# Modulation vectors: eight k-steps over four column groups of the array, with the vectors padded to 32 columns

### What is the reference?

```python
def modulation(cvec, w, b):
    m = jax.nn.silu(cvec) @ w + b
    return [t[:, None, :] for t in jnp.split(m, 6, axis=-1)]

def reference(x, c, ctx, c_ctx, w_mod, b_mod, ...):
    ...
    sh_a, sc_a, ga_a, sh_f, sc_f, ga_f = modulation(c, w_mod[l], b_mod[l])
    csh_a, csc_a, cga_a, csh_f, csc_f, cga_f = modulation(c_ctx[None], w_mod[l], b_mod[l])
    u = modulate(rmsnorm(x, pre_mix_g[l]), sh_a, sc_a)
    uc = modulate(rmsnorm(xc, pre_mix_g[l]), csh_a, csc_a)
    rq, rk, rv, rg, dq, dk, dv, gr, gd = split_cols(u @ w_in[l])
    ...                    # 4 heads of retention, 8 heads of differential attention, gates, w_out
    x = x + ga_a * rmsnorm(mix, post_mix_g[l])
    f = modulate(rmsnorm(x, pre_ffn_g[l]), sh_f, sc_f)
    x = x + ga_f * rmsnorm(peer_ffn(f, ...), post_ffn_g[l])
    return x
```

### Which lines change?

`csil` gets a tile of its own, with 32 columns for each k-step, of which 30 are zero. k-step k of a product goes to column group k % 4, that is to partitions 32g to 32g + 31 of the PSUM bank; the first four steps begin the four groups, the last four add to them. VectorE copies all 128 partitions instead of two. To turn a row, TensorE multiplies by `of_group` (128 x 2, ones where the partition is c or c_ctx of a group) in place of a 2 x 2 identity, which adds the four partial sums. Both kinds of product (512 and 256 columns) are changed.

```diff
--- before.py
+++ after.py
@@ -85,7 +85,8 @@
     d1 = np.arange(M1W, dtype=np.float32)[None, :] - LAG_W - p
     d2 = np.arange(M2W, dtype=np.float32)[None, :] - (TC - P) - p
     dist = np.concatenate([np.maximum(d1, 0), np.maximum(-d1, 0), d2 + TC, T - d2], axis=1)
-    small = np.concatenate([np.eye(P, dtype=np.float32), np.tile(np.arange(16, dtype=np.float32), (P, 1))], axis=1)
+    of_group = (np.arange(P)[:, None] % 32 == np.arange(2)[None, :]).astype(np.float32)
+    small = np.concatenate([np.eye(P, dtype=np.float32), np.tile(np.arange(16, dtype=np.float32), (P, 1)), of_group], axis=1)
     tok = np.arange(T)
     pos = np.stack([tok // GRID_W, tok % GRID_W], axis=1).astype(np.float32)
 
@@ -125,7 +126,8 @@
     work = sb("work", 8 * D)
     tables = sb("tables", 2 * M1W + 3 * M2W + M1W)
     rope_t = sb("rope_t", NT * ROPE_W)
-    small_t = sb("small_t", P + 16)
+    small_t = sb("small_t", P + 18)
+    csil_t = sb("csil", KT * 32)
     vT = sb("vT", NROWS)
     stat = sb("stat", 672)
     ones = sb("ones", P)
@@ -159,11 +161,11 @@
             [ks(half_of("d_hi_1a", "tables", DW, DHALF)[:, :], KT // 2),
              ks(half_of("d_hi_1b", "region_z", 0, DHALF)[:, :], KT // 2)]]
     mod_w = ks(region_z[:, DHALF:DHALF + GW])
-    mod_row = region_z[0:2, DHALF + GW:DHALF + GW + 512]
+    mod_row = region_z[:, DHALF + GW:DHALF + GW + 512]
 
     WC = [r[:, 0:KT * 512].rearrange("p (k n) -> p k n", k=KT)
           for r in (wring[:, UW:UW + KT * 512], wring[:, UW + KT * 512:], region_z, region_u)]
-    ident, iota16 = small_t[:, 0:P], small_t[:, P:P + 16]
+    ident, iota16, of_group = small_t[:, 0:P], small_t[:, P:P + 16], small_t[:, P + 16:P + 18]
     mT = fT = region_u[:, 0:KT * T].rearrange("p (k t) -> p k t", k=KT)
     y_sb = region_y[:, 0:NT * D].rearrange("p (t n) -> p t n", t=NT)
     sg_sb = region_y[:, NT * D:].rearrange("p (t n) -> p t n", t=NT)
@@ -215,12 +217,12 @@
     kTd = [kT, piece(second, TA)]
     v_d = [v_sb[:, :, 0:P], piece(second, NTA * P).rearrange("p (t n) -> p t n", t=NTA)]
 
-    mod_row1 = work[0:2, 2048:4096]
+    mod_row1 = work[:, 2048:4096]
 
     at[0] = 0
     cin = piece(stat, 2 * KT)
     csig = piece(stat, 2 * KT)
-    csil = piece(stat, 2 * KT).rearrange("p (k j) -> p k j", j=2)
+    csil = csil_t[:, :].rearrange("p (k j) -> p k j", j=32)
     eps_t = piece(stat, 1)
     ss, rms, rstd = piece(stat, 8), piece(stat, 8), piece(stat, 8)
     modv = piece(stat, 32).rearrange("p (k j) -> p k j", j=2)
@@ -402,6 +404,13 @@
                 last = pe.matmul(out_ap, src[1][:, k, tile], hi(k), start=False, stop=(k == KT - 1))
             return last
 
+        def vector_product(out_bank, cols, rhs):
+
+            for k in range(KT):
+                g = k % 4
+                last = pe.matmul(out_bank[32 * g:32 * (g + 1), cols], csil[:, k, :], rhs(k), start=(k < 4), stop=(k >= 4))
+            return last
+
         def slot_product(out_ap, t, n, src=(u_hi, u_lo)):
             return product3(out_ap, t, lambda k: slots[n][2][:, k, :], lambda k: slots[n][1][:, k, :], src)
 
@@ -422,12 +431,13 @@
         def turn_mod1(n):
             pe.wait_ge(s("mod1_row"), n + 1)
             for j in range(4):
-                last = pe.transpose(modps[:, n * 4 + j, :], mod_row1[:, (4 * n + j) * P:(4 * n + j + 1) * P], ident[0:2, 0:2])
+                last = pe.matmul(modps[:, n * 4 + j, :], mod_row1[:, (4 * n + j) * P:(4 * n + j + 1) * P], of_group,
+                                 start=True, stop=True)
             last.then_inc(s("mod1_turned"), 1)
 
         for n in range(4):
             pe.wait_ge(s(f"w_mod1_{n}"), 16)
-            product(ps[0:2, 6 + n % 2, :], lambda k: csil[:, k, :], lambda k: WC[n][:, k, :]).then_inc(s("mod1_used"), 1)
+            vector_product(ps[:, 6 + n % 2, :], slice(0, C1), lambda k: WC[n][:, k, :]).then_inc(s("mod1_used"), 1)
             if n >= 1:
                 turn_mod1(n - 1)
         turn_mod1(3)
@@ -499,14 +509,14 @@
 
             pe.wait_ge(s("mod_w"), 32 * h + 16 * u + 16)
             pe.wait_ge(s("d_tfree"), 6 * h + 3 * u + 4)
-            product(ps[0:2, 7 - u, 0:G1], lambda k: csil[:, k, :], lambda k: mod_w[:, k, :])\
+            vector_product(ps[:, 7 - u, :], slice(0, G1), lambda k: mod_w[:, k, :])\
                 .then_inc(s("mod_used"), 1)
 
         def turn_mod(h):
             pe.wait_ge(s("d_row"), 2 * h + 3)
             for j in range(4):
                 pe.matmul(modps[:, bass.ds(h * 4 + 16 + j, 1), :].rearrange("p c j -> p (c j)"),
-                          mod_row[:, j * P:(j + 1) * P], ident[0:2, 0:2], start=True, stop=True)
+                          mod_row[:, j * P:(j + 1) * P], of_group, start=True, stop=True)
 
         def fill(h, b, step):
             for kind, u in FILL[step]:
@@ -1005,8 +1015,10 @@
 
         dve.memset(eps_t, EPS).then_inc(s("eps_set"), 1)
         dve.memset(ones[:, :], 1.0)
+        dve.memset(csil_t[:, :], 0.0)
+        dve.drain()
         dve.wait_ge(s("csig"), 1)
-        tt(csil, cin.rearrange("p (k j) -> p k j", j=2), csig.rearrange("p (k j) -> p k j", j=2), ALU.mult)\
+        tt(csil[:, :, 0:2], cin.rearrange("p (k j) -> p k j", j=2), csig.rearrange("p (k j) -> p k j", j=2), ALU.mult)\
             .then_inc(s("csil_ready"), 1)
 
         dve.wait_ge(s("ld_lam"), 16)
@@ -1051,7 +1063,7 @@
                 dve.wait_ge(s("ret_v_hi"), 1)
                 tt(slots[1][1], slots[1][0], slots[1][2].bitcast(F32), ALU.subtract).then_inc(s("ret_split_1"), 1)
             dve.wait_ge(s("mod1_used"), n + 1)
-            cp(mod_row1[:, n * C1:(n + 1) * C1], ps[0:2, 6 + n % 2, :]).then_inc(s("mod1_row"), 1)
+            cp(mod_row1[:, n * C1:(n + 1) * C1], ps[:, 6 + n % 2, :]).then_inc(s("mod1_row"), 1)
         dve.wait_ge(s("rows_turned"), 1)
         cp(vT[:, :], ps[:, 4, 0:NROWS])
         dve.drain()
@@ -1152,7 +1164,7 @@
                     take(h, u)
                 elif kind == "m":
                     dve.wait_ge(s("mod_used"), 2 * h + u + 1)
-                    cp(mod_row[:, u * G1:(u + 1) * G1], ps[0:2, 7 - u, 0:G1]).then_inc(s("d_row"), 1)
+                    cp(mod_row[:, u * G1:(u + 1) * G1], ps[:, 7 - u, 0:G1]).then_inc(s("d_row"), 1)
 
         def head_d(h, ahead):
             for t in range(NT):
```

### What did one profiled run look like?

How to read it: one execution, slowest core, us unless ns; L and a number is a source line. 1 busy time by engine, 2 the same in 40 slices (tenths; PEclk the granted TensorE clock), 3 DMA queues, 4 the chain that set the end, 5 groups by cost and what they waited for, 6 DMA issues and landing times.

```text
span 2426.7 us, 25311 instructions
## 1 busy us (share of the span) xinstructions
PE 2064.1 (85%) x8729; PEld 1280.0 (53%) x8729; DVE 1420.1 (59%) x3102; ACT 572.9 (24%) x1394; POOL 812.0 (33%) x588
## 2 busy tenths in 40 slices
PE   6888898999997889989889789788797797887786
PEld 2887787777776889744334334333343343332332
DVE  3534433444444734256776776777776767777765
ACT  3211111333332232122122212122221222221213
POOL 1113322111202323113444444434444444444441
PEclk9999999999998999999999999999899999999998
DMA  8101122223212113346999999999999999999996
GB/s 286 36 21 50 53 70 62 75 64 99 66 35 87 57 48 106 122 191 261 421 421 415 421 421 406 421 401 416 421 397 422 422 399 421 409 406 421 421 422 276
DMA packets 168712, 628.94 MB, mean 259 GB/s; under 512 B 10176, under 2 KB 95008, under 8 KB 102944
## 3 DMA queue, kind: packets, MB, share of 16 engines
q0 software_dynamic: 73728, 536.90, 53.5%
q1 hardware_dynamic: 94880, 90.71, 11.7%
HBM read 625.48 MB, written 2.10 MB: 259 GB/s over the span
## 4 chain that ended last, share of the span: by engine, by line
PE 51%; DMA 29%; DVE 12%; ACT 3%; issue 2%; DVEq 2%; POOL 0%; ACTq 0%; SPq 0%
PE ps L393 14%; PE ps L715 12%; DMA work<-in_peer_uv,wring 11%; DMA region_ab<-in_peer_uv,wring 10%; PE ps L400 7%; PE ps L401 7%; PE ps L402 7%; DMA wring<-in_peer_uv,wring 4%; DMA region_u<-in_peer_uv,wring 3%; PE ps L524 2%; DVE work L1353 1%; DVEq L1122 1%; DVE region_ab L1353 1%; DVE work L1123 1%; ACT work L733 1%
## 5 line engine op out<-in xcount | busy, mean ns | idle before, releaser
L1421 POOL DMA_INDIRECT work<-in_peer_uv,wring x188 | 213.3, 1135 | 355.4 <-PE ps L715 269.5
L1353 DVE CUSTOM_DVE_ANT_0 work<-work,region_z 128x1024 f32<-128x1024 f32 x188 | 228.3, 1225 | 129.8 <-DMA work<-in_peer_uv,wring 123.2
L1421 POOL DMA_INDIRECT region_ab<-in_peer_uv,wring x186 | 212.0, 1140 | 261.8 <-PE ps L715 246.6
L1353 DVE CUSTOM_DVE_ANT_0 region_ab<-region_ab,region_z 128x1024 f32<-128x1024 f32 x186 | 226.1, 1225 | 125.6 <-DMA region_ab<-in_peer_uv,wring 118.6
L400 PE MATMUL ps<-w_hi,u_hi 128*128 128x256 f32 x736 | 216.4, 294 | 30.8 <-DVE u_lo L1074 11.8
L715 PE MATMUL ps<-work,wring 128*128 128x512 f32 x380 | 195.0, 665 | 50.7 <-ACT wring L733 50.7
L401 PE MATMUL ps<-w_lo,u_hi 128*128 128x256 f32 x768 | 220.8, 287 | 0.0
L715 PE MATMUL ps<-region_ab,wring 128*128 128x512 f32 x364 | 177.5, 636 | 43.1 <-ACT wring L733 43.0
L402 PE MATMUL ps<-w_hi,u_lo 128*128 128x256 f32 x736 | 211.6, 288 | 0.0
L715 PE MATMUL ps<-region_ab,tables 128*128 128x512 f32 x380 | 178.2, 614 | 35.2 <-ACT tables L733 35.2
L733 ACT ACTIVATE wring<-wring 128x4 f32<-128x4 f32 (+1 forms) x160 | 33.2, 207 | 730.3 <-DVE wring L1353 729.9
(11 more groups left out here) (246 smaller groups left out, 3971.7 us busy)
## 6 DMA issues: line engine op xcount, KB each, us to landing
region_z<-in_w_mod SPq DMA_DIRECT2D x16, 1024.0 KB, 5.5
wring<-in_w_in SPq DMA_DIRECT2D x20, 512.0 KB, 6.7
region_z<-in_w_in SPq DMA_DIRECT2D x8, 1024.0 KB, 5.7
wring<-in_w_q SPq DMA_DIRECT2D x8, 1024.0 KB, 6.3
tables<-in_w_in SPq DMA_DIRECT2D x12, 512.0 KB, 7.6
wring<-in_w_mod SPq DMA_DIRECT2D x2, 2048.0 KB, 20.2
wring<-in_w_in SPq DMA_DIRECT2D x4, 1024.0 KB, 8.7
region_o<-in_w_in SPq DMA_DIRECT2D x4, 1024.0 KB, 5.4
```

The lines of the kernel that those rows point to most:

```text
L1353: dve.tensor_tensor_reduce(rows, rows, f_sb[:, t, :], 1.0, 0.0, ALU.mult, ALU.add, dots[:, b, e:e + 1]).then_inc(s("dots_done"), 1)
L1421: pool.indirect_dma_start(out=slot[i % NSLOTS], out_offset=None, in_=peer_uv[:, :], in_offset=bass.IndirectOffsetOnAxis(ap=idxs[:, n % NT, ...
```

### What were the times without the change?

| | |
|---|---|
| time, median of 3 runs | 2433.12 us (2430.89 to 2434.91) |
| profiled execution: time, span | 2428.55 us, 2426.7 us |
| TensorE matmul busy, share of the span | 2064.1 us, 85% |
| VectorE / ScalarE / GpSimd busy | 1420.1 / 572.9 / 812.0 us |
| 300 to 740 us (heads): TensorE matmul / VectorE / ScalarE busy, granted clock | 415.83 / 181.51 / 116.10 us of 440, 0.99 |
| load of the fourth 512 columns of `w_mod`: issued, time to landing | 18.45 us, 19.9 us |
| load of the first head's v weights (1 MB), issued after the second product: time to landing | 8.6 us |
| VectorE idle before the copies of line 1155, until their product is done, from 300 us on | 30.3 us, 15 waits |

### What was predicted before the run?

The prediction took TensorE to bound both stages, the opening's products and the heads. Heads 30 us plus opening 8 us summed to 38 us off, giving 2395 us, range 2381 to 2418, with 0.84 for faster.

### Did it help?

The kernel now needs 1.1% less time.

The kernel takes 2403.44 us (median of 4 runs, 2399.44 to 2410.06) against 2434.01 us before, a ratio of 0.9885 with a 95% interval of 0.9869 to 0.9902. By the ratio that is about 28 us faster; the two medians lie 30.6 us apart. The profiled execution took 2404.46 us, with a span of 2402.7 us.

The account below looks back on a forecast made before the run.

Parts of the forecast that it names:

- Passes in different column groups run side by side: Both product stages on TensorE: four groups overlap as the scores' row groups do, 256 columns taking 1.2 to 1.4 us.
- The rival: Products: column groups share the 128 entry rows, so no overlap; 0.2 to 0.5 us added each, about 2438 us; slower 0.07.
- Heads, 30 us: Attention heads: 16 products save 2.3 us each, 37 us, counted as 30 us because VectorE must keep pace.
- the allowance of 7 us for VectorE's copies: Heads: 37 us of product savings cut to 30 us, as VectorE idles 2 us before each copy.
- Copies and turns keep their sizes: Opening and heads: VectorE's copies and TensorE's turns of rows keep their sizes per partition; no time added for them.
- Opening, 8 us: Opening: 20 of 27.7 us could go, but v-weight split holds the last copy, moving from 54.7 to about 46.5 us.
- The expert stage merely starts earlier: Expert stage: only its start moves earlier; no saving of its own in the sum.
- the main term: Heads: 16 products of 256 columns save 2.3 us each, 37 us before the allowance for copies.

### Why was the prediction right, and where its sum was off?

**Passes in different column groups run side by side: right, and the main cause.** The prediction took this over from the attention scores, whose two row groups were seen to overlap, and estimated 1.2 to 1.4 us for a product of 256 columns. It takes 1.07 us in place of 3.61 us, 3.37 times as fast. With the padding, the separate tile and the new turn kept, but all steps in one group, the product took 3.64 us and the kernel 2428.9 us, a ratio of 0.9984 (0.9961 to 1.0006) to before. So the gain of the change, from 2434.01 to 2403.44 us (ratio 0.9885, about 28 us), comes from the overlap; at most 9.5 us of it, the lower end of that interval, could come from the rest of the change. The Trainium skill, in "TensorE: Matmul & The Clock Gate", section "Measured speedup vs the span model", has 2.38 times for three column tiles; this trace, with four groups and 16 passes, agrees that the groups overlap.

**The rival, passes one after another with 0.2 to 0.5 us on top: did not happen.** Neither the load of 32 columns of weights nor a change between ways of using the array shows as a cost of that size: with one group the padded product took 3.64 us against 3.61 us.

**Heads, 30 us: mis-sized; about 23 us.** With only these 16 products spread the kernel took 2410.42 us (ratio 0.9907, 0.9873 to 0.9941, that is 14 to 31 us). The trace is sharper: from the start of the last retention head's last product, which lies ahead of the attention heads, to their last copy 373.2 us pass in place of 394.4 us, 21.2 us less. The step that failed is the allowance of 7 us for VectorE's copies, taken from its mean idle time of 2 us before them. The products did save more than forecast, 2.54 us each in place of 2.3 us, but the mean hid two kinds of place. Before the change VectorE was idle for 2.67 us or more before the second copy of each head, and for only 0.84 to 1.21 us before the first copy of seven of them: that product stands beside the softmax of the head before, and VectorE comes to the copy only when the softmax is done. At the place read the product ended at 515.64 us, the copy began at 517.30 us, and the projection that needs the bank waited 2.13 us. In the eight heads this wait grew from 4.2 to 15.6 us. It brought a second loss that the prediction did not have: five stretches of 3.4 us with a granted clock of 0.50, 1.2 GHz in place of 2.4 GHz, each beginning at most 1.4 us behind the end of such a wait, about 1.7 us each. Products 38.1 us shorter from the first copy to the last, less 11.4 us of waiting and 8.5 us of clock, leave 18.2 us; the trace has 18.6 us. So the 7 us allowed were 20 us.

Two runs show that it was this. With the first product of each head put back to one group the kernel took 2402.71 us, as fast as with all spread (2403.44 us). With it left spread, but moved behind another projection, into the other PSUM bank, and copied ahead of that projection's rotation, so that TensorE has work while VectorE finishes the softmax, the kernel took 2384.05 us (ratio 0.9789), the wait fell to 4.6 us, and no stretch at the lower clock was left behind it; one of 6.8 us stood elsewhere, behind a wait for the softmax. The heads were then 38.0 us shorter than before, by the same two marks.

**Copies and turns keep their sizes: right for the copies, wrong for the opening's turns.** A copy of 512 columns took 0.68 us before and after. A turn in the opening has eight instructions in place of four and took 1.05 us at the upper clock and 1.87 us at the lower, in place of 0.41 us. The last of them stands in the chain that holds the opening.

**Opening, 8 us: near in size by luck, and wrong in its steps.** With only the opening spread the kernel took 2425.45 us (ratio 0.9965, 0.9944 to 0.9985), about 8 us, with 4 and 14 us as the ends of the interval. That the split of the first head's v weights would hold the last copy is what the trace shows. But the copy was to come 8.2 us earlier, at 46.5 us, and came 3.7 us earlier, at 50.95 us. The load landed at 44.9 us, 3.8 us earlier than before and not 7: its issue, behind the two other loads of the same head, began at 34.80 us in place of 40.08 us, and it took 10.1 us to land in place of 8.6 us. The split took 4.18 us in place of 2.29 us, because it now ran beside GpSimd's own split, which ended at 48.88 us. And the last turn took 1.5 us longer. The first projection starts 3.5 us earlier (82.47 to 78.99 us).

What came behind that was not in the prediction. In the first retention head of the profiled execution three short scalar operations of VectorE took 1.93, 2.37 and 4.21 us before the change, each ending about 0.15 us after an instruction of GpSimd, and 0.29, 0.30 and 1.88 us after it. So that head's last product starts 9.4 us earlier (133.57 to 124.17 us). This depends on how the two engines happen to fall together: with the opening spread and the first product of each attention head in one group, two of these operations took 4.58 and 4.20 us, and the product started only 2.8 us earlier. Nor did it last: from there to the same product of the last retention head 224.7 us pass in place of 217.5 us, with a granted clock of 0.92 in place of 0.95, so that 2.3 us of the 9.4 us were left (351.10 to 348.83 us). What the opening is worth is therefore known only from the median of the ten runs, and no run separates its parts.

**The expert stage merely starts earlier: right.** The first gathered row is asked for at 1036.4 us in place of 1060.2 us, 23.8 us earlier, and the spans of the two profiled executions differ by 24.0 us.

The forecast of 2395 us was 8 us too low, and its range held the time: the main term was undersized by a little, the copies' allowance by 13 us.

### What carries over to other kernels?

Products with a handful of stationary columns can have their k-steps spread over four column groups, with the partial sums added by the matmul that turns the row; here that made each product of 256 columns 3.4 times as fast, at the price of turns of 1.05 us in place of 0.41 us in the opening. Before counting the gain, look at the engine that empties the bank and read its slack at each place on its own: a mean of 2 us hid places with 0.84 us, and half of the faster products of the heads gained next to nothing. The remedy is to put other work of TensorE between the product and the first instruction that needs its bank back, which here was worth about 19 us more (2403.44 to 2384.05 us).

### What did the runs show of the hardware?

A wait of 2.13 us of TensorE in a stretch that was otherwise busy was followed by 3.4 us at a granted clock of 0.50; before the change, with a wait of 0.51 us at the same place, the clock stayed at 1.00. Of seven such waits of 2.13 to 2.18 us in the heads five were followed by such a stretch and two were not. In the opening, where the products now leave TensorE idle, the granted clock from 30 to 70 us was 0.57 against 0.84, and the fourth product took 3.64 us, twice its share of the first two. The Trainium skill says in "TensorE: Matmul & The Clock Gate", section "What's actually happening", that "the default state is throttled, and activity releases the throttle"; these rows agree.

A subtraction of two SBUF tensors on VectorE took 4.18 us beside a GpSimd instruction that ended 2.0 us after it had begun, and 2.29 us alone. In three other runs with the opening spread it took 3.12, 3.77 and 4.19 us, and each time, as here, it ended 2.15 or 2.16 us after that instruction of GpSimd. The Trainium skill, in "SBUF — State Buffer", section "SBUF: two separate sides", calls the port pair that the two engines share an exclusive lock, held for the whole instruction, where VectorE has two inputs in SBUF and GpSimd reads SBUF; 2.0 us of waiting and 2.2 us of work agree with that.
